# Attention values as transposed products in column tiles, with probabilities divided beforehand

**Profiler page.** How to read it: one execution, slowest core, us unless ns; L and a number is a source line. 1 busy time by engine, 2 the same in 40 slices (tenths; PEclk the granted TensorE clock), 3 DMA queues, 4 the chain that set the end, 5 groups by cost and what they waited for, 6 DMA issues and landing times.

```text
span 1179.6 us, 13246 instructions
## 1 busy us (share of the span) xinstructions
PE 1089.6 (92%) x5311; PEld 523.0 (44%) x5311; DVE 242.3 (21%) x414; ACT 187.3 (16%) x349; POOL 114.6 (10%) x210
## 2 busy tenths in 40 slices
PE   8999999998999898998998889888999998889887
PEld 7888989562334332432343334323433433233222
DVE  6558742150011010110110111101110100010001
ACT  5425533131001000100010001000100110010000
POOL 3110000201010001000100010001000110100000
PEclk9999999998999998998999999999999999999999
DMA  8755234957999999999999999999999999999996
GB/s 271 255 187 184 92 144 186 399 226 308 428 428 429 428 426 428 428 429 428 428 429 427 429 428 428 429 428 429 428 401 429 428 428 429 427 429 427 427 430 284
DMA packets 47856, 440.24 MB, mean 373 GB/s; under 512 B 5985, under 2 KB 8625, under 8 KB 22993
## 3 DMA queue, kind: packets, MB, share of 16 engines
q1 hardware_dynamic: 47024, 438.61, 89.3%
q10 hardware_dynamic: 800, 1.18, 0.3%
HBM read 438.71 MB, written 1.07 MB: 373 GB/s over the span
## 4 chain that ended last, share of the span: by engine, by line
PE 48%; DMA 38%; ACT 1%; issue 1%; DVE 1%; SPq 0%; DVEq 0%
DMA ring<-in_w_gate_up 35%; PE ps L1533 22%; PE ps L1555 9%; DMA reg_a<-in_w_gate_up 3%; PE ps L1252 3%; PE ps L1419 2%; PE ps L1485 2%; PE ps L1564 2%; PE ps L1383 2%; PE ps L1342 1%; PE ps L1317 1%; PE ps L1499 1%; PE ps L1329 1%; PE ps L1513 0%; PE ps L1311 0%
## 5 line engine op out<-in xcount | busy, mean ns | idle before, releaser
L1555 PE MATMUL ps<-ring,reg_r 128*64 128x512 f32 x1024 | 228.5, 598 | 9.2 <-ACT reg_r L788 9.2
L1533 PE MATMUL ps<-ring,reg_b 128*64 128x512 f32 x768 | 186.9, 636 | 46.3 <-DMA ring<-in_w_gate_up 46.3
L1146 DVE TENSOR_SCALAR reg_r<-ps 128x512 f32<-128x512 f32 x32 | 22.1, 692 | 748.5 <-PE ps L1533 748.5
L1555 PEld LDWEIGHTS ps<-ring,reg_r 128*64 128x64 f32 x1024 | 83.7, 137 | 131.9 <-issue 127.4
L1533 PEld LDWEIGHTS ps<-ring,reg_b 128*64 128x64 f32 x768 | 56.6, 146 | 172.3 <-issue 107.3
L1533 PE MATMUL ps<-ring,reg_a 128*64 128x512 f32 x512 | 114.1, 596 | 2.9 <-DMA ring<-in_w_gate_up 2.9
L783 ACT ACTIVATE reg_r<-reg_r 128x512 f32<-128x512 f32 x32 | 20.1, 630 | 474.6 <-DVE reg_r L1146 474.6
L617 POOL TENSOR_TENSOR vals_r<-halves,vals 128x128 fp32r<-128x128 f32 x31 | 12.4, 401 | 770.5 <-PE ps L1493 770.5
L1533 PEld LDWEIGHTS ps<-ring,reg_a 128*64 128x64 f32 x512 | 35.1, 137 | 73.1 <-issue 67.0
L1533 PE MATMUL ps<-gates,reg_a 128*64 128x512 f32 x256 | 57.8, 593 | 3.8 <-DMA gates<-in_w_gate_up 3.8
L1533 PE MATMUL ps<-reg_a,reg_b 128*64 128x512 f32 x256 | 57.9, 594 | 3.7 <-DMA reg_a<-in_w_gate_up 3.6
(11 more groups left out here) (217 smaller groups left out, 984.2 us busy)
## 6 DMA issues: line engine op xcount, KB each, us to landing
ring<-in_w_gate_up SPq DMA_DIRECT2D x79, 2048.0 KB, 23.8
ring<-in_w_down SPq DMA_DIRECT2D x63, 2048.0 KB, 21.4
reg_b<-in_w_gate_up SPq DMA_DIRECT2D x16, 2048.0 KB, 24.1
gates<-in_w_gate_up SPq DMA_DIRECT2D x16, 2048.0 KB, 25.7
reg_a<-in_w_gate_up SPq DMA_DIRECT2D x16, 2048.0 KB, 27.2
ring<-in_w_in SPq DMA_DIRECT2D x10, 2048.0 KB, 8.7
ring<-in_w_out SPq DMA_DIRECT2D x2, 2048.0 KB, 10.1
xres<-in_x SPq DMA_DIRECT2D x4, 512.0 KB, 12.7
```

What stands on the lines that cost most here:

```text
L1533: mm = pe.matmul(bank(4 + w)[n * SLOTS:(n + 1) * SLOTS, :], xT[k // 4][:, k % 4, u * SLOTS:(u + 1) * SLOTS], slot[:, at_c:at_c + BANK], st ...
L1555: last = pe.matmul(bank(6)[n * SLOTS:(n + 1) * SLOTS, :], midT[:, b, j, :], slot[:, b * D + n * BANK:b * D + (n + 1) * BANK], start=(j == ...
```

**Starting point.**

| what | before |
|---|---|
| time, median of 3 | 1182.12 us (1181.81 to 1182.17) |
| profiled execution: its own time | 1181.3 us |
| profiled execution: span | 1179.6 us |
| TensorE busy | 1089.6 us (92%) |
| VectorE busy | 242.3 us (21%) |
| ScalarE busy | 187.3 us (16%) |
| granted TensorE clock, whole span | 0.982 |
| 117.4 to 147.0 us: TensorE, VectorE, ScalarE busy | 29.29, 20.67, 15.66 us of 29.60 |
| 147.0 to 186.7 us: TensorE, VectorE, ScalarE busy | 38.91, 14.55, 14.92 us of 39.70 |
| share of the DMA engines, 194 to 225, 225 to 290, 290 to 384 us | 0.98, 0.71, 1.01 |

**Task.**

```python
# dilated: per group g of 3
s = q @ k.T * 64 ** -0.5 + bias;  s = where(valid, s, -1e30)
m = max(s); p = exp(s - m); den = sum(p)
o = (p @ v) / den;  lse = m + log(den)
mix = softmax(stack(lses));  o_a = sum(mix * stack(outs))      # 4 head slots, 256 wide

# forgetting: 8 heads, 512 wide
s = q @ k.T * 64 ** -0.5 + c_q - c_k                            # c = cumulative log gate
o_b = softmax(where(causal, s, -1e30)) @ v

gate = sigmoid(g_logit + b_gate)
merged = gate[:D] * (o_a @ w_branch_a) + gate[D:] * (o_b @ w_branch_b)
x = x + merged @ w_out
x = x + routed_ffn(rmsnorm(x))                                  # top 4 of 32 experts, SwiGLU
```

**Change tried.**

- The value product is turned round: the values (128 keys x 64) are the stationary operand, the turned probabilities (128 keys x 128 queries) stream. The result is 64 x 128, already transposed. Head i of a pair goes to partitions i*64 onwards of the bank. The blocks of a pair are listed so that its two heads alternate.
- The division comes before the value product: VectorE takes the reciprocal of a pair's two sums and multiplies its probabilities in place (`shares`), after adding the next pair's scores. Turning a pair waits for this.
- The copy of the turned probabilities writes each block of 128 columns backwards (`turned`).
- ScalarE copies each finished pair from its bank into oT. The three divisions of outputs, the 12 turning products with `anti` and their two copies are gone. oT now lies in `reg_n`.

```diff
@@ -100,7 +100,7 @@
 def blocks(p):
 
     kind, t, _ = PAIRS[p]
-    return [(i, g, k) for i in range(2) for g in range(GROUPS if kind == "a" else 1) for k in range(t + 1)]
+    return [(i, g, k) for g in range(GROUPS if kind == "a" else 1) for k in range(t + 1) for i in range(2)]
 
 
 
@@ -197,8 +197,7 @@
 
         h = reg_n[:, :].rearrange("p (t d) -> p t d", t=TT)
         oflat = reg_n[:, :]
-        o_a = oflat[:, 0:TT * SLOTHEADS * HD].rearrange("p (t d) -> p t d", t=TT)
-        o_b = oflat[:, TT * SLOTHEADS * HD:TT * (SLOTHEADS * HD + FW)].rearrange("p (t d) -> p t d", t=TT)
+        oT = oflat[:, 0:6 * SEQ].rearrange("p (k s) -> p k s", k=6)
         hn_hi = reg_n_r[:, :].rearrange("p (t d) -> p t d", t=TT)
         hn_lo = hT_hi_f[:, :].rearrange("p (t d) -> p t d", t=TT)
 
@@ -207,6 +206,11 @@
         def by_k(x, t):
 
             return x[:, t, :].rearrange("p (k q) -> p k q", k=KB)
+
+        def turned(x):
+
+            b = x.rearrange("p (m q) -> p m q", q=P)
+            return bass.AP(b.tensor, b.offset + P - 1, [b.ap[0], b.ap[1], [-1, P]])
 
         def x_by_k(t):
 
@@ -234,7 +238,6 @@
 
         vflat = vflat_t[:, :]
         hw = TT * TOPK * NE
-        oT = vflat[:, 0:6 * SEQ].rearrange("p (k s) -> p k s", k=6)
         x1T = vflat[:, 512:512 + KB * SEQ].rearrange("p (k s) -> p k s", k=KB)
         hit = reg_r[:, D:D + hw].rearrange("p (t k e) -> p t k e", t=TT, k=TOPK)
         ghit = reg_r[:, D + hw:D + 2 * hw].rearrange("p (t k e) -> p t k e", t=TT, k=TOPK)
@@ -476,7 +479,7 @@
             in_chunk_read(sp, NIN - 1)
             for c in range(2):
                 expert_load(sp, 0, c, False)
-            sp.wait_ge(oT_ps, 2)
+            sp.wait_ge(sc_ps, NPAIR)
             expert_load(sp, 1, 0, True)
 
             sp.wait_ge(gate_ps, NGB // 2)
@@ -715,14 +718,18 @@
                     if n >= 4:
                         act.wait_ge(pv, n - 3)
                     w = len(PIECES[n][1]) * P
-                    act.activation(probsT[n % 4][:, 0:w], bank(4)[:, 0:w], ACT.Copy).then_inc(pT_ok, 1)
+                    act.activation(turned(probsT[n % 4][:, 0:w]), bank(4)[:, 0:w].rearrange("p (m q) -> p m q", q=P),
+                                   ACT.Copy).then_inc(pT_ok, 1)
+                if what == "values" and (n + 1 == len(PIECES) or PIECES[n + 1][0] > PIECES[n][0]):
+                    p = PIECES[n][0]
+                    kind, t, s0 = PAIRS[p]
+                    act.wait_ge(pv, n + 1)
+                    act.activation(oT[:, s0 // 2 + (0 if kind == "a" else 2), t * P:(t + 1) * P],
+                                   bank(6 + p % 2)[:, 0:P], ACT.Copy).then_inc(oT_ok, 1)
                 if what == "fill" and n % (2 * PER_GB) == 2 * PER_GB - 1:
                     if n // (2 * PER_GB):
                         gates_out(n // (2 * PER_GB))
 
-            act.wait_ge(oT_ps, 1)
-            act.activation(oT[:, :, 0:P], ps[0][:, 0:6 * P].rearrange("p (k s) -> p k s", k=6),
-                           ACT.Copy).then_inc(oT_act, 1)
             gates_out(NGB // 2 - 1)
             act.wait_ge(gate_raw, NGB // 2)
             for j in range(KB):
@@ -921,14 +928,14 @@
 
             dve.wait_ge(consts, 13)
 
-            def attn_out(n, u0, u1, src, dst):
-
-                dve.wait_ge(pr_ok, u1)
-                dve.reciprocal(rden[:, u0:u1], den[:, u0:u1]).then_inc(rden_ok, 1)
-                dve.wait_ge(rden_ok, n)
-                dve.wait_ge(pv, 1 + max(i for i, (p, _) in enumerate(PIECES) if 2 * p < u1))
-                dve.tensor_tensor(dst.rearrange("p (u d) -> p u d", d=HD), src.rearrange("p (u d) -> p u d", d=HD),
-                                  rden[:, u0:u1].unsqueeze(2).to_broadcast([P, u1 - u0, HD]), ALU.mult).then_inc(o_ok, 1)
+            def shares(p):
+
+                dve.wait_ge(pr_ok, 2 * p + 2)
+                dve.reciprocal(rden[:, 2 * p:2 * p + 2], den[:, 2 * p:2 * p + 2]).then_inc(rden_ok, 1)
+                dve.wait_ge(rden_ok, p + 1)
+                for i in range(2):
+                    pr = probs[p % 2][:, i, 0:width(p)]
+                    dve.tensor_scalar(pr, pr, rden[:, 2 * p + i:2 * p + i + 1], None, ALU.mult).then_inc(share_ok, 1)
 
             for what, p in ATTENTION:
                 if what != "scores":
@@ -952,6 +959,8 @@
                         dve.scalar_tensor_tensor(out=probs[p % 2][:, i, 0:nk], in0=bank(2 * i + p % 2)[:, 0:nk],
                                                  scalar=cum[:, t, s0 + i:s0 + i + 1], in1=causal[:, SEQ - nk:SEQ],
                                                  op0=ALU.add, op1=ALU.add).then_inc(sc_add, 1)
+                if p:
+                    shares(p - 1)
                 dve.wait_ge(sc_add, 2 * p + 2)
                 dve.tensor_reduce(amax[:, 2 * p:2 * p + 2], probs[p % 2][:, :, 0:width(p)], AX_X, ALU.max).then_inc(mx, 1)
                 dve.wait_ge(mx, p + 1)
@@ -970,14 +979,7 @@
                     if p in LO_AT[c]:
                         half = LO_AT[c].index(p)
                         rest_of_chunk(c, slice(half * KB // 2, (half + 1) * KB // 2))
-                if p == NPA + 1:
-                    attn_out(1, 0, NUA, bank(6), o_a.rearrange("p t d -> p (t d)"))
-                if p == NPA + FH // 2 + 1:
-                    attn_out(2, NUA, NUA + FH, bank(7), o_b[:, 0, :])
-            attn_out(3, NUA + FH, NU, bank(6), o_b[:, 1, :])
-
-            dve.wait_ge(oT_ps, 2)
-            dve.tensor_copy(oT[:, :, P:SEQ], ps[1][:, 0:6 * P].rearrange("p (k s) -> p k s", k=6)).then_inc(oT_dve, 1)
+            shares(NPAIR - 1)
 
             for j in range(KB):
                 dve.wait_ge(br_ps, j + 1)
@@ -1321,7 +1323,7 @@
             def turn(n):
 
                 p, bs = PIECES[n]
-                pe.wait_ge(pr_ok, 2 * p + 2)
+                pe.wait_ge(share_ok, 2 * p + 2)
                 if n:
                     pe.wait_ge(pT_ok, n)
                 for m, (i, g, k) in enumerate(bs):
@@ -1333,14 +1335,12 @@
                 p, bs = PIECES[n]
                 kind, t, s0 = PAIRS[p]
                 pe.wait_ge(pT_ok, n + 1)
-                if p == NPA + FH // 2:
-                    pe.wait_ge(o_ok, 1)
-                ob = bank(6) if kind == "a" or t == 1 else bank(7)
+                if p >= 2:
+                    pe.wait_ge(oT_ok, p - 1)
                 for m, (i, g, k) in enumerate(bs):
-                    o = (t * SLOTHEADS + s0 + i if kind == "a" else s0 + i) * HD
                     v0 = (g * SLOTHEADS + s0 + i) * HD if kind == "a" else AW + (s0 + i) * HD
-                    last = pe.matmul(ob[:, o:o + HD], probsT[n % 4][:, m * P:(m + 1) * P], vals[:, k, v0:v0 + HD],
-                                     start=((i, g, k) == (i, 0, 0)),
+                    last = pe.matmul(bank(6 + p % 2)[i * HD:(i + 1) * HD, 0:P], vals[:, k, v0:v0 + HD],
+                                     probsT[n % 4][:, m * P:(m + 1) * P], start=(g == 0 and k == 0),
                                      stop=(k == t and g == (GROUPS - 1 if kind == "a" else 0)))
                 last.then_inc(pv, 1)
 
@@ -1359,19 +1359,12 @@
                 if what == "values":
                     values(n)
 
-            pe.wait_ge(o_ok, 3)
-            for t in range(TT):
-                for b in range(6):
-                    src = o_a[:, t, b * P:(b + 1) * P] if b < 2 else o_b[:, t, (b - 2) * P:(b - 1) * P]
-                    last = pe.matmul(ps[t][:, b * P:(b + 1) * P], src, anti[:, :], start=True, stop=True)
-                last.then_inc(oT_ps, 1)
             for n in range(FILLS - LATE, FILLS):
                 fill(n)
 
             dma_done(NIN)
             dma_done(NIN + 1)
-            pe.wait_ge(oT_act, 1)
-            pe.wait_ge(oT_dve, 1)
+            pe.wait_ge(oT_ok, NPAIR)
             for j in range(KB):
                 if j == 1:
                     pe.wait_ge(gate_raw, NGB // 2)
```

More of the change, by code:

```diff
@@ L345, in build @@
         sc_ps, sc_add, mx, nmx, pr_ok = (sem(n) for n in ("sc_ps", "sc_add", "mx", "nmx", "pr_ok"))
-        pT_ps, pT_ok, pv, rden_ok, o_ok = (sem(n) for n in ("pT_ps", "pT_ok", "pv", "rden_ok", "o_ok"))
-        oT_ps, oT_act, oT_dve, br_ps, br_mul = (sem(n) for n in ("oT_ps", "oT_act", "oT_dve", "br_ps", "br_mul"))
+        pT_ps, pT_ok, pv, rden_ok, share_ok = (sem(n) for n in ("pT_ps", "pT_ok", "pv", "rden_ok", "share_ok"))
+        oT_ok, br_ps, br_mul = (sem(n) for n in ("oT_ok", "br_ps", "br_mul"))
         mT_ok, wo_ps, x1_ok = sem("mT_ok"), sem("wo_ps"), sem("x1_ok")
```

**Predicted.** TensorE, busy nearly without a gap from 117 to 194 us, was taken to hold the chain there, the weight stream from 384 us. Terms -2.7 - 3.9 + 3.9 = -2.7 us gave 1179.4 us, range 1176.2 to 1183.2 us.

**Effect.** Run time stayed within half a per cent, up by 0.37%.

| | before | after |
|---|---|---|
| time, median | 1181.73 us (1180.12 to 1184.11, 14 runs) | 1185.77 us (1184.14 to 1190.17, 14 runs) |
| ratio after / before, 95% interval | | 1.0037 [1.0029, 1.0046] |
| profiled execution: its own time, span | 1181.3, 1179.6 us | 1186.79, 1184.8 us |
| granted TensorE clock, whole span | 0.982 | 0.979 |

The change makes the kernel 0.37% slower, some 4 us. The chain of waits of the kernel after says where they lie (start us, us, what; it answers the earlier trace rows). L1254 are the gate products, L1319 the scores, L1331 the turning of the probabilities, L1342 the value products, L954 and L959 VectorE's additions, L934 and L938 the reciprocals and multiplications, L710 the exponentials, L1376 the branch products.

What follows compares the result with a forecast made beforehand.

Steps and rivals of the forecast that it cites:

- A loss in the attention part reaches the end whole: Attention stretch: expert weight loads start only when its gate blocks end, so any gain or loss there reaches the end whole.
- The final turning goes, 2.68 us: After attention, ahead of the branch products: the 24 turning instructions are removed, saving 2.68 us.
- The value products save 3.9 us, from 105 to 72 ns per instruction: Attention's value products on TensorE: 120 instructions go from 105 to an estimated 72 ns on two column halves, saving 3.9 us.
- The division adds stalls of 3.9 us: TensorE's turns wait for VectorE: about 0.3, 1.0, 1.4, 0.2 us on dilated pairs, 1.0 at the last; 3.9 us.
- Copies and backward writes mostly hide: Attention: the twelve small ScalarE copies and the backward writes should mostly hide; no time was added for them.
- The rival to the slower side: Attention: column halves don't overlap (107 ns, no saving), slower backward copies hold TensorE at 18 pieces; 1187 us, slower 0.13.

**Why the prediction was wrong.**

It forecast 1179.4 us, a gain of 2.7; the kernel takes 1185.77 us, 4.0 more than before. The main cause is where the division stands in VectorE's order: a pair's probabilities are divided only after VectorE has waited for the next pair's scores and added them, and TensorE waits for the result. With the same work moved ahead of that wait, and nothing else changed, the kernel took 1180.09 us, 5.7 us less; with the division left out altogether 1179.58 us, 6.2 us less.

- **A loss in the attention part reaches the end whole.** Right. The first weight transfer in the chain starts 5.05 us later (389.26 for 384.21 us), and the span ends 5.2 us later.
- **The final turning goes, 2.68 us.** Right, but for 0.15 us that the gate products behind the last value product take longer. From the last value product to the branch products it is 4.75 us (193.69 to 198.44) for 7.28 us.
- **The value products save 3.9 us, from 105 to 72 ns per instruction.** This is one of the two terms that failed. In the twelve pieces of eight instructions (four blocks of probabilities, two instructions each) the products came out as forecast (0.59 us, 74 ns each). In the six pieces of four they did not: 0.37 us for 0.39, 92 ns each for 98. So the products themselves saved 3.1 us (120 x 33 ns in the forecast is 4.0, not 3.9). And the term left out what the new shape does to its neighbours. The weight load stands still for 0.17 us when TensorE goes from a 128x128 to a 128x64 stationary operand and again on the way back, and five gate products behind a piece take 0.79 us for 0.65, 2.4 us for 17 such groups. That leaves 0.7 us. With the old products put back and the rest of the change kept, the time from the end of pair 1's scores to the end of the last scores grew by only 0.29 us (60.17 for 59.88). The median was about 1 us higher (1186.8 us), which the spread of the runs doesn't resolve.
- **The division adds stalls of 3.9 us.** This is the other. The mechanism was named and the durations were right (1.82 us of additions, 1.15 us for the two multiplications of 768 where 1.14 was estimated), and the waits at pairs 1 and 2 measured 0.92 and 1.32 us, forecast 1.0 and 1.4. What failed is the cover of the other pairs and the cost of a turn behind a wait. The prediction took fourteen gate products (matmuls of the branch gates) as cover for every pair; ahead of pairs 7 and 10 only five stand, and these two waits, called "none", are 0.78 and 0.92 us. And a turn behind a wait costs 0.22 us more (0.66 us for 0.44 with four instructions), which seven pairs newly pay, three of them behind waits of 0.1 us or less. The last pair's wait is 1.42 us for 0.5 before (forecast 1.0 more). In all the division cost 5.9 us instead of 3.9: leaving it out shortened the time from the end of pair 1's scores to the last value product from 67.62 to 61.73 us.
- **Copies and backward writes mostly hide.** Right but for one place. The backward copy of 512 columns takes 0.60 us, as the forward one did, and TensorE's waits for it are 0.3 us before and after. Of the twelve small copies the one ahead of the last pair's exponentials (0.28 us) lies in the chain: with the division left out TensorE waits 0.7 us for these exponentials, before the change 0.5.
- **The rival to the slower side**, halves that don't overlap and slow backward copies, did not happen: eight instructions take 0.59 us on two halves, for 1.02 with both heads on one. The kernel is slower by the terms that the forecast itself had, at other sizes.

In the traces, from the end of pair 1's scores to the branch products, all of it at full clock, it is 69.52 us before and 72.37 us after, +2.85 us. This is the sum of three parts: 2.53 us saved behind the last value product, 0.51 us saved ahead of it by the rest of the change (62.24 us before, 61.73 with the division left out), and 5.89 us lost by the division (67.62). The 0.51 us are the 0.7 of the value products less the 0.2 of the small copy.

The measured medians are 4.0 us apart. What accounts for the rest isn't isolated. It may go with the clock: among the runs with a granted clock of 0.987 or more the medians are 1180.88 us before (10 of the 26 runs beside the experiments) and 1184.16 us after (3 of 14), 3.3 us apart. Below that clock both kernels are slower, and the kernel after had such runs more often. Whether its longer waits bring that about stays open; fourteen runs are few. One profile shows what it would look like: with the old products put back and the waits for the division kept, the granted clock fell to 0.50 right behind a wait of 0.91 us for a division and stayed there from about 186.5 to 200 us. From the end of the last scores to the branch products it took 18.16 us, for 12.49 us in the kernel after, which has the same wait and no such fall.

The half clock at 119 us as main cause is ruled out. The kernel with the division left out had such a spell at the same place, which cost it 1.5 us too, and its span is the shortest (1177.9 us for 1179.6 before). The kernel with the division moved ahead had one twice as long as the kernel after, and its span is still 3.9 us shorter (1180.9 for 1184.8 us).

**What to carry to other kernels.**

Before a step is put into an engine's fixed order, ask what that engine is waiting for at that point, and whether the step needs it. Here VectorE sat idle for 3.15 us while a division became ready, and made it only after the work it had been idle for; its busy share (21%) showed nothing of it. Where a static list has cover work between producer and consumer, count the cover at every pair, above all where the list breaks off for another reason (here five products for fourteen, because a bank of gates was full). And a matmul made quicker by another array shape is priced with the matmuls on both sides of it: small pieces in between others pay for the passage each time.

**What the runs showed of the hardware.**

- A passage between a 128x128 and a 128x64 stationary operand held the weight loads for 0.17 us in each direction. Eight short instructions on two halves take 0.59 us for 0.84, but the five gate products behind them 0.79 us for 0.65: of 0.25 us saved 0.14 are given back.
- 64-column products on different halves run side by side: eight f32 instructions of 128 streamed columns advance TensorE by 0.59 us, on one half by 1.02 us. The 0.17 us of the passage are in both; without them it is 0.42 and 0.85 us.
- A group of four turning instructions takes 0.66 us when it had to wait for its operand, be it 1.4 us or 0.1, and 0.44 us in the stream.
- The granted clock fell to 0.5 for some 3 to 7 us from 119 us on in the profiles of three kernels (the kernel after, the one without the division, the one with the division earlier). TensorE had made turning products from 112.4 us to 116 us, had then been idle for 1.5 us, and had run the first scores and the first gate sums for some 1.5 us when the clock fell. In the other three profiles the same work and the same idle time were followed by a full clock. The Trainium skill, "TensorE: Matmul & The Clock Gate", Part 1, says that the gate goes by how busy TensorE has lately been; these profiles agree only in that the fall comes soon after an idle stretch, and what decides between the two outcomes isn't shown.
